# Attention on compressed values, w_v and the gates applied by channels behind it, latents three groups ahead

**Profile.** How to read it: one execution, slowest core, us unless ns; L and a number is a source line. 1 busy time by engine, 2 the same in 40 slices (tenths; PEclk the granted TensorE clock), 3 DMA queues, 4 the chain that set the end, 5 groups by cost and what they waited for, 6 DMA issues and landing times.

```text
span 346.5 us, 8275 instructions; the slowest of 8 cores (340.9 to 346.5 us)
## 1 busy us (share of the span) xinstructions
PE 326.6 (94%) x2512; PEld 208.5 (60%) x2512; DVE 219.8 (63%) x471; ACT 212.8 (61%) x440; POOL 66.8 (19%) x129
## 2 busy tenths in 40 slices
PE   5998689999999989999999999999999999999990
PEld 2345336877567656765677656856677556866650
DVE  1447615987888699749873888355672665165635
ACT  2588616887355854587549746667557547665624
POOL 5556302313043220022002200003000000000001
PEclk9999969999999999999999999999999999999996
DMA  7999997498505623603053002400033002300113
GB/s 142 205 183 209 197 222 121 105 199 235 165 2 174 177 67 118 216 13 124 3 175 114 1 3 85 160 2 3 0 124 121 2 3 71 112 3 0 55 69 121
DMA packets 11051, 35.53 MB, mean 103 GB/s; under 512 B 1377, under 2 KB 1905, under 8 KB 11010
## 3 DMA queue, kind: packets, MB, share of 16 engines
q1 hardware_dynamic: 8418, 27.41, 23.6%
q0 software_dynamic: 2448, 7.08, 14.1%
q10 hardware_dynamic: 144, 0.52, 0.4%
HBM read 33.70 MB, written 8.39 MB: 121 GB/s over the span
## 4 chain that ended last, share of the span: by engine, by line
PE 86%; DMA 5%; ACT 2%; issue 2%; DVE 2%; POOL 1%; DVEq 0%; ACTq 0%; POOLq 0%
PE bank L594 17%; PE bank L504 16%; PE bank L536 14%; PE bank L486 9%; PE bank L614 8%; PE bank L428 6%; DMA wag<-w_ag 4%; PE bank L457 2%; PE bank L468 2%; PE bank L416 2%; PE bank L400 2%; PE bank L559 1%; PE bank L479 1%; PE bank L622 1%; PE bank L514 1%
## 5 line engine op out<-in xcount | busy, mean ns | idle before, releaser
L727 ACT ACTIVATE pTb<-bank 128x512 bf16<-128x512 f32 x128 | 74.8, 598 | 42.2 <-PE bank L594 37.7
L594 PE MATMUL bank<-qr,keys 128*128 128x512 bf16 (+1 forms) x160 | 54.6, 357 | 0.0
L594 PE MATMUL bank<-qa,keys 128*128 128x512 bf16 (+1 forms) x160 | 54.5, 357 | 0.0
L614 PEld LDWEIGHTS bank<-Vaug,pTb 128*128 128x128 bf16 x512 | 38.1, 98 | 21.9 <-issue 1.8
L614 PE MATMUL bank<-Vaug,pTb 128*128 128x129 bf16 x512 | 48.4, 220 | 0.4 <-ACT pTd L737 0.2
L1005 POOL TENSOR_SCALAR stat<-stat 128x1 f32<-128x1 f32 (+1 forms) x31 | 10.2, 329 | 196.4 <-DVE junk L983 140.3
L486 PE MATMUL bank<-wag,xnT 128*128 128x512 bf16 x128 | 32.8, 403 | 3.8 <-DMA wag<-w_ag 3.7
L504 PE MATMUL bank<-xnT,wpi 128*128 128x256 bf16 x256 | 30.4, 273 | 0.0
L504 PE MATMUL bank<-xnT,wpg 128*128 128x256 bf16 x256 | 29.6, 273 | 0.0
L945 DVE TENSOR_TENSOR y<-bank,y 128x512 f32<-128x512 f32 x28 | 19.3, 689 | 16.0 <-PE bank L536 16.0
L536 PE MATMUL bank<-wo,poT 128*128 128x512 bf16 x112 | 28.7, 379 | 0.2 <-issue 0.2
(11 more groups left out here) (124 smaller groups left out, 559.1 us busy)
## 6 DMA issues: line engine op xcount, KB each, us to landing
xt<-x SPq DMA_DIRECT2D x15, 512.0 KB, 7.2
y<-x SPq DMA_DIRECT2D x14, 512.0 KB, 4.3
out<-y SPq DMA_DIRECT2D x14, 512.0 KB, 2.8
rot<-rot_t SPq DMA_DIRECT2D x8, 384.0 KB, 7.2
wo<-w_o POOLq DMA_DIRECT2D x4, 512.0 KB, 9.1
wag<-w_ag POOLq DMA_DIRECT2D x2, 512.0 KB, 13.3
wpg<-w_pg POOLq DMA_DIRECT2D x2, 512.0 KB, 20.7
wpi<-w_pi POOLq DMA_DIRECT2D x2, 512.0 KB, 22.9
```

The source lines that it names most:

```text
L594: ins = e.matmul(s_bank(st)[:, cols], lhsT=keys[:, half, which], rhs=of(q), start=(half == 0 and k == 0), stop=(half == 1), skip_group_che ...
L614: ins = e.matmul(o_ap(p, hp, h, i, 0, 129), lhsT=pt[:, 256 * h + 128 * i:256 * h + 128 * i + 128], rhs=Vaug[:, m, 2 * hp + h, 0:129], star ...
L727: e.activation(out=pt[:, :], in_=s[:, 0:512], func=AF.Exp, scale=SCALE).then_inc(s_ex, 1)
```

**Timings so far.**

| | before |
|---|---|
| time, median of 3 runs | 346.14 us (345.69 to 346.62) |
| profiled execution, time and span of its slowest core | 348.16 us, 346.5 us |
| spans of the 8 cores | 340.9 to 346.5 us |
| busy: PE, DVE, ACT, POOL | 326.6, 219.8, 212.8, 66.8 us |
| chain that ended last | PE 86%, DMA 5%, ACT 2%, issue 2%, DVE 2% |
| moved by DMA | 35.53 MB, mean 103 GB/s |

**Computes.**

```python
# x (8, 2048, 1024) f32, 16 meta tokens in front, 4 heads, CHUNK = 64
u = rmsnorm(h, norm_g) @ w_in
pool_in, pool_gate, c_q, c_kv, k_r, attn_gate = split(u)        # 512, 512, 256, 128, 64, 512
pool_out = silu(pool_gate) * pool_mixer(pool_in, pool_w, pool_scale)   # trailing windows 2, 4, 8, 16
q  = (rmsnorm(c_q, q_norm_g) @ w_q_b)      # per head 128 plain + 64 rotated
kv = (rmsnorm(c_kv, kv_norm_g) @ w_kv_b)   # per head 128 keys + 128 values, out of 128 latent channels
p  = softmax(scale * (q_nope . k_nope + q_rope . k_rope), block-causal by chunks of 64)
attn_out = silu(attn_gate) * (p @ v)
h = h + concat([pool_out, attn_out]) @ w_out
out = rmsnorm(h, final_norm_g)[:, 16:]
```

**Change tried.** Attention works on the 128 normalised latent channels themselves (vals, evals), one copy for all heads; w_v is applied behind it (vp), by channels, and the gate is multiplied there, so ga is computed by channels too. The two heads' rotated queries lie in one 256-column tile, and keys gets a third plane, in which the other half of the rows is zero. AHEAD goes from 2 to 3, buffers follow (XR = 4), EARLY reaches to group 2 and both it and the shares are written anew.

```diff
-ON_PE = ("gb", "xtr", "lat", "ctr", "wa", "qa", "qr", "v", "ga", "pim", "pi", "pg", "pm", "ot", "op", "lot", "lop")
-AHEAD = 2
+ON_PE = ("gb", "xtr", "lat", "ctr", "wa", "qa", "qr", "ga", "pim", "pi", "pg", "pm", "ot", "vp", "op", "lot", "lop")
+AHEAD = 3
+HEAD = 3
+XR = AHEAD + 1
+LAST_BANKS = (("lot", 1), ("vp", NP - 1, 1), ("lop", 1, 1))
...
 EARLY = """
-    xs0 gb1 gb0 sq0 xs1 gb2 sq1 rot0 sq2 xtr0 load0 xs2 cn0 xtr1 lat0 xtr2 xs3 cn1 cn2 sq3 load1 lat1 rot1 lat2
-    ctr0 sq4 wa0 sq5 xs4 xtr3 ctr1 load2 ctr2 wa1 load3 lat3 qr00 qr01 xs5 sq6 xtr4 v02 load4 v00 xs6 lat4 qa00
-    xtr5 xtr6 lat5 cn3 ctr3 ga01 ctr4 cn4 ga11 lat6 cn5 sq7 cn6 qa11 qa10 qa01 ctr5 v12 qr10 ga10 ctr6 ga00 sq8
-    pg00 xs7 qr11 v20 load6 qr20 qr21 v01 v21 qa20 v11 pg01 sq9 sc000 pim pi00 pi01 xs8 xs9 win00 xtr7 sc001 sc010
...
+    sq0 xs0 gb0 sq1 rot0 xs1 gb1 load0 sq2 xtr0 gb2 xtr1 lat0 xs2 load2 lat1 xtr2 sq3 lat2 cn0 sq4 ctr0 ctr1 cn1
+    sq5 xtr3 xs3 ctr2 cn2 xs4 wa0 wa1 lat3 xs5 xtr4 load1 sq6 rot1 qa01 qa00 ga00 load3 lat4 xs6 xtr5 ga01 ga11
+    load4 sq7 ctr3 cn3 qr00 cn4 qr01 xtr6 ga10 ctr4 sc000 xs7 sc001 qr10 qa10 lat5 sc010 sc011 qa11 ao00 load6
+    pv000 pv001 xtr7 sc100 sq8 cn5 lat6 qr11 sc101 pv010 pv011 sc102 xs8 ao01 sc103 cn6 ctr5 lat7 pg01 pg00 sc110
...
 HOT = {
-    ("xtr", 0): 6, ("lat", 2): 2, ("wa", 1): 2, ("lat", 1): 2, ("v", 1, 0): 2, ("wa", 0): 10, ("ga", 1, 0): 2,
-    ("ctr", 1): 6, ("xtr", 2): 4, ("ctr", 0): 2, ("lat", 5): 2, ("xtr", 1): 6, ("ga", 0, 1): 2, ("qr", 0, 1): 6}
+    ("xtr", 0): 10, ("xtr", 1): 6, ("xtr", 2): 2, ("lat", 1): 2, ("lat", 0): 2, ("lat", 2): 4, ("ctr", 2): 2,
+    ("wa", 0): 4, ("ctr", 0): 10, ("ctr", 6): 2, ("wa", 1): 4, ("xtr", 3): 2}
...
     ev.insert(ev.index(("sc", steps[-3])), ("lot", 0))
-
-    ev += [("lop", 0, 0)] + late + [("lop", 0, 1), ("lop", 1, 0), ("lot", 1), ("lop", 1, 1)]
+    ev.insert(ev.index(("sc", steps[-1])), ("vp", NP - 1, 0))
+
+    ev += [("lop", 0, 0)] + late + [("lop", 0, 1), ("lot", 1), ("lop", 1, 0), ("vp", NP - 1, 1), ("lop", 1, 1)]
...
-                    for k in range(4):
+                    for k in range(5):
                         ins = e.transpose(out=unit_bf(b)[:, k, 0:M], in_=cn[t % 2][0:M, 128 * k:128 * k + 128],
                                           identity=ident[0:M, 0:M])
...
-                elif kind == "v":
...
-                    e.matmul(bank[:, 0:512], lhsT=keys[:, 0, which], rhs=wv[:].rearrange("q h d -> q (h d)"),
-                             start=True, stop=True).then_inc(filled[b], 1)
-                elif kind == "ga":
...
-                elif kind in ("pi", "pg"):
+                elif kind in ("pi", "pg", "ga"):
...
+                elif kind == "vp":
...
+                    for g in range(2):
+                        ins = e.matmul(bank[:, 256 * g:256 * g + 256], lhsT=wv[:, 2 * hp + g, :],
+                                       rhs=oT[p % 2][:, 2 * hp + g, :], start=True, stop=True)
...
+                    for k, (c0, w, which, of) in enumerate(parts):
+                        e.matmul(s_bank(st)[:, c0:c0 + 2 * w], lhsT=keys[:, 0, which], rhs=of(qa[p % XR][:, hp]), start=(k == 0),
+                                 stop=False, skip_group_check=True)
+                    for h in range(2):
+                        for c0, w, which, of in parts:
+                            ins = e.matmul(s_bank(st)[:, c0 + w * h:c0 + w * h + w], lhsT=keys[:, 1 + h, which],
+                                           rhs=of(qr[p % XR][:, hp:hp + 1]), start=False, stop=True,
+                                           skip_group_check=True)
...
-                                               rhs=Vaug[:, m, 2 * hp + h, 0:129],
+                                               rhs=vals[:, m, 0:129],
...
+                    for c in range(2 if t < NT else 1):
+                        e.tensor_copy(out=vals[r:r + 64, 2 * p + i + c, 0:128], in_=new[64 * c:64 * c + 64, :])
+                    e.tensor_copy(out=evals[64 * i:64 * i + 64, p % XR, 0:128], in_=new[64:128, :]).then_inc(s_cv, 1)
...
-                    for h in range(2):
-                        r = slice(64 * h, 64 * h + 64)
-                        ins = e.tensor_tensor(out=qr[p % 3][r, hp, 256 * h:256 * h + 256], in0=tcs[r, 0, :],
-                                              in1=tcs[r, 1, :], op=ALU.add)
-                    ins.then_inc(s_qr, 1)
+                    e.tensor_tensor(out=qr[p % XR][:, hp, :], in0=tcs[:, 0, :], in1=tcs[:, 1, :],
+                                    op=ALU.add).then_inc(s_qr, 1)
...
-                        for i in range(2):
-                            c0 = 128 * (2 * hp + h)
-                            e.scalar_tensor_tensor(out=ao[p % 2][:, i, c0:c0 + 128], in0=o_ap(p, hp, h, i, 0, 128),
-                                                   scalar=rden[:, r0 + i:r0 + i + 1], in1=sga[p % 2][:, i, c0:c0 + 128],
-                                                   op0=ALU.mult, op1=ALU.mult).then_inc(s_ao, 1)
+                        c0 = 128 * (2 * hp + h)
+                        e.tensor_tensor(out=ao[p % 3][:, :, c0:c0 + 128], in0=o[:, :, 0:128],
+                                        in1=rden[:, r0:r0 + 2].unsqueeze(2).broadcast_to([128, 2, 128]),
+                                        op=ALU.mult).then_inc(s_ao, 1)
...
+                    e.tensor_tensor(out=aoT[p % 2][:, 2 * hp:2 * hp + 2, :].rearrange("q h t -> q (h t)"),
+                                    in0=bank[:, 0:512],
+                                    in1=sga[p % 2][:, 2 * hp:2 * hp + 2, :].rearrange("q h t -> q (h t)"),
+                                    op=ALU.mult).then_inc(emptied[b], 1)
```

More of the change, by code:

```diff
@@ new lines @@
+    win01 pv201 sc204 pv202 ctr8 xtr9 sc205 xtr10 pv203 win02 xs12 qa30 ao20 mean00 y win03 pv204 sc210 pv205
+    sc211 lat9 qr30 sq13 sc212 pm00 vp00 mean01 sc213 pv210 pg10 qr31 pv211 lat10 sc214 cn9 vp01 pm01 pi10 qa31
+    sc215 ctr9 cn10 xs13 sq14 pv212 op000 ctr10 pi11 qa41 win10 op001 win11 mean10 op010 win12 pg11 ssq0 op011
+    xtr11 win13 qr40 xtr12 qr41 pv213 ot1 fin0 mean11 lat11 ssq1 ga20 lat12 pm10 ga21 cn11 vp10 cn12 pi20 vp11
+    xs14 ctr11 pm11 ctr12 pi21 qa51 qa40 qr50 op100 qr51 win20 pg20 win21 qa50 op101 win22 win23 mean20 op110
@@ L94, in project @@
             out.append((at, ("ot", p)))
+        elif k[:2] == "vp":
+            out.append((at, ("vp", p, int(k[2]))))
         elif k[:2] == "op":
@@ L114, in schedule @@
     ev = [event_of(name) for name in EARLY.split()]
-    late = [("pv", (1, 1, 2)), ("pv", (1, 1, 3)), ("ao", 1, 1)]
-    for p in range(2, NP):
+    late = [("pv", (HEAD - 1, 1, 2 * HEAD - 2)), ("pv", (HEAD - 1, 1, 2 * HEAD - 1)), ("ao", HEAD - 1, 1)]
+    for p in range(HEAD, NP):
         ev += [("ga", p, 0)] + late + [("ga", p, 1), ("pg", p, 0), ("pg", p, 1)]
@@ L158, in schedule @@
         assert at["pi", p, 0] < at["pi", p, 1] < at["win", p, 0]
-        if p + 3 < NP:
+        assert max(at["ga", p, 0], at["ga", p, 1]) < min(at["vp", p, 0], at["vp", p, 1])
+        if p + 1 < NP:
+            assert at["ot", p] < at["vp", p, 0] < at["vp", p, 1] < at["op", p, 0, 0]
+            assert p < 2 or at["vp", p - 2, 1] < at["ot", p]
+        if p + XR < NP:
             for k in ("ga", "pi", "pg"):
-                assert max(at[k, p, 0], at[k, p, 1]) < at["xtr", 2 * p + 7], k
-            assert at["sc", (p, 1, 2 * p + 1)] < min(at["qa", p + 3, 0], at["qa", p + 3, 1], at["qr", p + 3, 0])
-            assert at["pv", (p, 1, 2 * p + 1)] < at["v", p + 3, 2]
+                assert max(at[k, p, 0], at[k, p, 1]) < at["xtr", 2 * (p + XR) + 1], k
+            assert at["pv", (p, 1, 2 * p + 1)] < at["cn", 2 * (p + XR) + 1]
+            assert at["sc", (p, 1, 2 * p + 1)] < min(at["qa", p + XR, 0], at["qa", p + XR, 1], at["qr", p + XR, 0])
         if p + 2 < NP:
@@ L211, in build_nc @@
             assert e not in ring, e
[L212 to L217, removed]
+            b = (len(ring) - sum(x in ring for x in LAST_BANKS)) % (NB if ("scores",) in ring else 8)
+            if e in LAST_BANKS:
+                b = NB + (len(step_no) + LAST_BANKS.index(e)) % 3
             fills[b] += 1
@@ L276, in build_nc @@
         SB4 = SB3 + 2 * NT
[L278 to L280 removed]
+        keys = sb("keys", (128, 3, LK), BF16)
+        vals = sb("vals", (128, NT, 130), BF16)
+        evals = sb("evals", (128, XR, 130), BF16)
         xt = [sb("xt%d" % i, (128, D), F32) for i in range(3)]
@@ L285, in build_nc @@
         xm = sb("xm", (128, 8, NMETA), BF16)
-        xnT = [sb("xnT%d" % i, (128, 8, 256), BF16) for i in range(3)]
-        cn = [sb("cn%d" % i, (128, 512), BF16) for i in range(2)]
+        xnT = [sb("xnT%d" % i, (128, 8, 256), BF16) for i in range(XR)]
+        cn = [sb("cn%d" % i, (128, 640), BF16) for i in range(2)]
         lraw = [sb("lraw%d" % i, (128, 448), F32) for i in range(2)]
@@ L290, in build_nc @@
         cqT = [sb("cqT%d" % i, (128, 2, 256), BF16) for i in range(2)]
```

(113 more changed lines are left out.)

88 lines of the change are left out of this document (34 added, 54 removed).

**Predicted.** TensorE was taken to set the pace from 60 us on, with its losses earlier. From 346.1 us: columns -0.8, start -5, tail +0.8, about 341.1 us; predicted 341.2 us, range 335.8 to 346.8.

**Outcome.** Run time went up by 2.1%.

| | before | after |
|---|---|---|
| time, median | 346.38 us (345.69 to 347.97, 4 runs) | 354.29 us (352.26 to 354.71, 4 runs) |
| ratio, 95% interval | | 1.021 (1.0157 to 1.0263) |
| profiled execution, time and span of its slowest core | 348.16 us, 346.5 us | 352.26 us, 350.7 us |
| median span of the 8 cores | 343.75 us | 349.15 us |
| busy: PE, DVE, ACT | 326.6, 219.8, 212.8 us | 325.5, 219.0, 206.4 us |

A forecast was written before the change was run, and what follows sets the result against it.

The forecast's parts named there:

- the start: First 50 us: w_ag asked for earlier and scores begun sooner give TensorE ready work, less idling and slow matmuls; -5 us.
- later hand-overs from 60 us on: From 60 us TensorE sets the pace; shorter VectorE and ScalarE work is worth nothing there; no term for later hand-overs.
- the columns: TensorE matmul columns: value projection dropped, 5.2 us; projection behind attention adds 3.4 us, fifth transpose 0.9 us; net -0.8 us.
- the tail: After the last heads: two projections, a product and hand-overs, +1.4 us, less about 0.6 us for fewer normalising products; +0.8 us.
- The way to slower that I named: Gates ahead of covering latent work: TensorE waits as long and cools, denser VectorE stalls it; about 348 us; slower 0.16.

The follow-up runs named there:

- Two other variants of the old order: Kernel with values alone in the old order, changed by giving the projection's events the changed kernel's shares: 361.45 us; or by moving two evictions to ScalarE: 368.71 us.

**Why the prediction was wrong.**

Forecast were 341.2 us; measured were 354.3 us, against 346.4 us before.

- **The main cause.** TensorE runs out of ready work between 50 and 180 us: its idle time there rose from 2.6 to 9.3 us on the median core. 2.0 us less before 50 us and 0.9 us more behind the last attention product make it +5.6 us together; the median core's span grew by 5.4 us. The largest single piece is a table that comes late. The change asks for the gate weights (w_ag) ahead of the weights of the rotated queries (w_qr), which are asked for at 36.5 in place of 22.6 us, and sets group 0's rotated queries behind the gates. Only when these queries are made is a buffer free for group 2's rotation table, so its load starts at 48.4 in place of 34.8 us. It lands 11.26 us later; VectorE stands for 5.8 us, TensorE for 3.9 us, as no ready work stands ahead of the transposes that need it, and TensorE then works at a mean clock of 0.91 from 60 to 80 us. With these two places of the order put back, so that the table is asked for by 37.9 us, the kernel took 350.4 in place of 354.3 us (ratio to before 1.0115 in place of 1.021), with full clock on seven of eight cores from 50 to 80 us: about 3.3 of the 7.3 us that the two ratios make of 346.4 us. With only a part of that table loaded apart it took 351.7 us; the 3.9 us gap went, and later waits behind VectorE took its place. The other 4 us or so have no one cause that a run shows.
- **The step that failed: the start, -5 us.** It said that with w_ag asked for earlier and scores begun sooner "PE has ready work". The wait for w_ag did go. But the idle time of the first 50 us fell only from 8.5 to 6.5 us on the median core. The 3.7 us wait that I counted, and the 2 us from slow matmuls, were those of the slowest core: four others idled under 1.2 us from 40 to 50 us, six of eight were at full clock up to 50 us, and the second slowest core, 0.3 us shorter, waited only 0.2 us for w_ag. And ready work ran out right behind: the step put the other side of the new order, that w_qr, the rotated queries and the table all come later, at nothing. The trace of before could have warned: VectorE already waited 3.9 to 6.8 us for this very table on every core, and TensorE lost at most 0.9 us behind it, since its wait for w_ag or other work covered it. With that cover gone it lost 1.4 to 4.2 us.
- **Put at nothing without a reason: later hand-overs from 60 us on.** That shorter work on VectorE and ScalarE is worth nothing while TensorE is full says nothing of work that is handed over later. Evictions moved from ScalarE (the values) to VectorE (the product behind w_v): from 120 to 180 us VectorE is busy 50.2 us, 48.0 before, and ScalarE 27.8, 37.1 before. From 80 to 180 us TensorE idles 4.6 in place of 2.2 us, in pieces of 0.2 to 1.3 us behind several VectorE and ScalarE operations. With two evictions given to ScalarE, beside the order put back, the kernel took 348.5 us (1.0034 of before), but the idle time of this stage fell only to 4.0 us. Which of these small waits would have to go first was not settled.
- **What the parts are worth.** I booked the compressed values as a gain of 0.8 us of columns and the new order as a gain of 5 us. With the values alone in the old order the kernel took 359.3 us, 12 us more than before, though TensorE's busy time was the same within 0.8 us. So here the new order did not add to a gain, it paid back some 5 of the 12 us. Two other variants of the old order took 361.5 and 368.7 us; that no order for the values with latents two groups ahead is cheap has not been shown. The new order without the compressed values was not run.
- **Not settled: the columns.** Forecast -0.8 us; TensorE's busy time fell from 326.6 to 325.5 us, but 0.8 us of that are four dummy matmuls fewer, and with the values alone and all the dummies it rose by 0.8 us. Two matmuls of 256 columns in place of one of 512 cost little (48.9 us for the second half of the full score steps, 48.5 before), as forecast.
- **Right: the tail.** Forecast +0.8 us; from the last attention product to the end it is 14.9 in place of 14.0 us.
- **The way to slower that I named** had 348 us: gates that wait as long (they did not) and VectorE stalling TensorE (it did, but for a table, which that way did not have). Its time was 6 us short.

The Trainium skill, in "DMA: Bandwidth & Descriptors", section "Rules for kernel authors", says to issue a DMA early and wait on it late. The trace agrees: asked for at 48.4 us and needed 5.7 us later (VectorE began to wait at 54.1 us), a load that takes 11.26 us there cannot be hidden. The Trainium skill's page "Trainium Kernel Development and Optimization", section "Best Practices", names double buffering as the way to overlap; here two buffers hid this load from VectorE only when the event that gives the buffer back came early enough: asked for by 37.9 us, with the same two buffers, VectorE did not wait for it.

**What to carry to other kernels.**

When an order is rewritten, go through every buffer that its work reads, the small tables too: for each ask which event gives it back, when the load is then issued, and how long a load takes at that point of the trace. Before you count a wait as gained, look for the waits that lie under it on the other engines. When evictions move between engines in a kernel whose order is written by hand, busy time says little: look at what each engine does just before each hand-over. And size a wait at the start from all cores, not from the slowest alone.

**What the runs showed of the hardware.**

A gap of 3.9 us on TensorE was followed by a stretch at the lower of its two clocks, in which eight matmuls took 2.89 in place of 1.51 us, and the mean clock from 60 to 80 us was 0.91: by estimate some 1.8 us (0.09 of 20 us) on top of the gap. Tables of 384 KB took from 3.2 to 11.3 us to land within one run, the longest while the DMA engines' share was 1.02; a part of 128 KB, asked for at 41.1 us with a share of 1.03, took 15.4 us, so here the smaller load was not the quicker one. On VectorE one product of 256 elements per partition with a broadcast reciprocal of the row sum took 425 ns; the two products of 128 with a scalar in its place took 346 ns each.
